# Two transformer blocks on one core: forget sums in fewer products, six banks for the memory's projections, other fillings between the heads, and neighbourhood queries ahead of the log-gates' sums

**Profiler page.** The page is one execution under the profiler, slowest core; times in us unless marked ns, Lnnn a source line. Parts: engine busy times, 40 slices in busy tenths (PEclk is TensorE's granted clock), DMA queues, the critical chain, the costliest instruction groups (busy, mean ns, idle before and its releaser), DMA issues.

```text
span 1185.3 us, 15065 instructions
## 1 busy us (share of the span) xinstructions
PE 1017.5 (86%) x6174; PEld 834.6 (70%) x6174; DVE 557.2 (47%) x850; ACT 417.3 (35%) x690; POOL 212.3 (18%) x292
## 2 busy tenths in 40 slices
PE   5899779898979877976999898888899879898976
PEld 5786669787869667844788666556678758676865
DVE  3756454343434554214544844443644423655653
ACT  4345334242333455214531222222224345212442
POOL 2500031101010133320001100000423001740002
PEclk8999989999999888988998889989899999999989
DMA  9633064465655421323004343313422242113040
GB/s 302 220 108 107 4 216 163 135 226 174 211 174 182 161 74 33 101 72 106 1 3 134 132 143 107 107 36 107 143 72 73 90 142 72 36 64 115 1 142 35
DMA packets 83801, 134.11 MB, mean 113 GB/s; under 512 B 4858, under 2 KB 42668, under 8 KB 83477
## 3 DMA queue, kind: packets, MB, share of 16 engines
q1 hardware_dynamic: 79520, 120.54, 30.8%
q0 software_dynamic: 3456, 9.13, 2.3%
q10 hardware_dynamic: 756, 3.48, 0.8%
HBM read 132.04 MB, written 1.10 MB: 112 GB/s over the span
## 4 chain that ended last, share of the span: by engine, by line
PE 64%; DVE 11%; ACT 9%; DMA 6%; issue 5%; POOL 4%; ACTq 0%; POOLq 0%; SPq 0%; DVEq 0%
PE banks L515 27%; PE banks L679 8%; PE banks L776 5%; ACT w_hi L1140 5%; PE banks L797 5%; DVE w_lo L1619 5%; PE banks L666 4%; PE banks L558 4%; PE banks L647 3%; PE banks L654 2%; PE banks L593 2%; DMA wraw<-in_w_down 2%; DVE uT_lo L1632 1%; POOL arena L2470 1%; PE banks L619 1%
## 5 line engine op out<-in xcount | busy, mean ns | idle before, releaser
L1619 DVE TENSOR_TENSOR w_lo<-wraw,w_hi 128x2048 fp32r<-128x2048 f32 (+3 forms) x75 | 176.4, 2353 | 233.6 <-ACT w_hi L1140 233.6
L1140 ACT CAST w_hi<-wraw 128x2048 fp32r<-128x2048 f32 (+3 forms) x75 | 139.4, 1859 | 214.0 <-PE banks L515 109.0
L515 PE MATMUL banks<-w_hi,uT_hi 128*128 128x512 f32 (+2 forms) x400 | 159.3, 398 | 19.8 <-DVE w_lo L1619 11.3
L515 PE MATMUL banks<-w_lo,uT_hi 128*128 128x512 f32 (+2 forms) x400 | 154.9, 387 | 0.0
L515 PE MATMUL banks<-w_hi,uT_lo 128*128 128x512 f32 (+2 forms) x400 | 154.9, 387 | 0.0
L515 PE MATMUL banks<-uT_hi,w_hi 128*128 128x256 f32 (+1 forms) x264 | 95.4, 361 | 17.7 <-DVE arena L2201 7.0
L515 PEld LDWEIGHTS banks<-w_hi,uT_hi 128*128 128x128 f32 x400 | 77.9, 195 | 35.2 <-issue 16.5
L515 PE MATMUL banks<-uT_lo,w_hi 128*128 128x256 f32 (+1 forms) x264 | 91.2, 346 | 0.0
L515 PE MATMUL banks<-uT_hi,w_lo 128*128 128x256 f32 (+1 forms) x264 | 91.0, 345 | 0.0
L515 PEld LDWEIGHTS banks<-w_hi,uT_lo 128*128 128x128 f32 x400 | 77.5, 194 | 14.3
L515 PEld LDWEIGHTS banks<-w_lo,uT_hi 128*128 128x128 f32 x400 | 78.1, 195 | 12.7
(11 more groups left out here) (264 smaller groups left out, 1924.6 us busy)
## 6 DMA issues: line engine op xcount, KB each, us to landing
wraw<-in_l_w_in SPq DMA_DIRECT2D x26, 1024.0 KB, 5.2
wraw<-in_l_w_mod SPq DMA_DIRECT2D x21, 1024.0 KB, 5.1
wraw<-in_w_up SPq DMA_DIRECT2D x12, 1024.0 KB, 6.1
wraw<-in_w_down SPq DMA_DIRECT2D x10, 1024.0 KB, 5.5
wraw<-in_l_w_out SPq DMA_DIRECT2D x8, 1024.0 KB, 5.1
wraw<-in_w_in SPq DMA_DIRECT2D x6, 1024.0 KB, 9.1
H<-in_w_down SPq DMA_DIRECT2D x6, 1024.0 KB, 5.6
H<-in_w_up SPq DMA_DIRECT2D x4, 1024.0 KB, 5.5
```

The costliest lines, as they stand in the source:

```text
L515: m = t.matmul(u.ps[:, 0:n], l[x], r[y], start=(kc + k + j == 0), stop=(kc == kparts - 1 and k == kn - 1 and j == 2))
L1140: a.copy(K.halves(name)[0], K.raw(name)).then_inc(K.sem("weights_hi"), 1)
L1619: v.tensor_tensor(lo, K.raw(name), hi.bitcast(F32), ALU.subtract).then_inc(K.sem("weights_lo"), 1)
```

**Timings so far.**

- runs of before: 1180.0, 1183.45, 1184.04 us; median 1183.45 us
- the profiled execution: 1186.65 us; its span 1185.3 us
- mean granted clock of TensorE over the span: 0.932
- PE busy: 1017.5 us, 86%
- DVE busy: 557.2 us, 47%
- ACT busy: 417.3 us, 35%
- POOL busy: 212.3 us, 18%
- moved by the DMA engines: 134.11 MB, a mean of 113 GB/s

**Reference program.**

```python
g = gates.reshape(B, T, 2, 2, MLSTM_HEADS)
ig = g[:, :, :, 0] + b_i
lf = jax.nn.log_sigmoid(g[:, :, :, 1] + b_f)
b = jnp.cumsum(fc, axis=-1)                                       # the forget sums
logw = jnp.where(causal, b[..., :, None] - b[..., None, :] + ic[..., None, :], -jnp.inf)
...
num = jnp.einsum('bhts,bhsv->bhtv', qk, vc) + ...
h = num / jnp.maximum(jnp.abs(den), jnp.exp(-m_t))[..., None]
...
hm = head_rmsnorm(jax.nn.sigmoid(mo) * merge_heads(h), h_norm, MLSTM_HEADS)
y = (jnp.concatenate([merge_heads(a), hm], axis=-1) * jax.nn.silu(z)) @ w_out
```

```python
lg = jax.nn.log_sigmoid(jnp.einsum('btdr,drk->dbtk', ga, w_gate) + b_gate) / GLA_TAU
bcum = jnp.cumsum(gc, axis=2)
att = jnp.einsum('bhtd,bhsd,bhtsd->bhts', qc, kc, decay)
```

**Patch.** A. The forget sums are built in 10 products in the place of 20. A product of `tri_u` or `tri_l` writes all four tiles of a direction at once (16 columns), and the products of `ones` write 3, 2 or 1 tiles. The columns of one direction are not adjacent in the bank: four lie together, and the next four are eight further on. B. A ring `wide` of six banks (0, 1, 2, 7, 4, 5) serves mq, `ga_rows`, mk and mv; `mrow` goes to bank 3. C. The fillings are 14 before mods 8, 16 behind head 0, and 14 behind heads 1 and 2, so that each ends with a tile. ACT's and DVE's programs follow: `ve_times_z(K, 0)` moves ahead of the second half of head 0's weights, and behind head 0 both z00.2 and z00.3 are taken out and both mo.0 and mo.1 split. D. In `te_gla` nq.0 and nq.1 run, on banks of their own, right behind the log-gates' products, ahead of `BT`; ACT and DVE take nq's four copies and the two splits that follow them (nk.0 and nk.1) ahead of BT's copies.

```diff
-def te_fm(K, name, fts, ready, t0, nt, between=None):
+def te_fm(K, name, fts, ready, t0, nt, between=None, ring=None):
...
-        for i in range(4):
-            for d in range(2):
-                if d == 0:
-                    src = [(j, "ones") for j in range(i)] + [(i, "tri_u")]
-                elif i < 2:
-                    src = [(i, "tri_l")] + [(j, "ones") for j in range(i + 1, 2)]
-                else:
-                    src = [(0, "ones"), (1, "ones"), (i, "tri_l")] + [(j, "ones") for j in range(i + 1, 4)]
-                m = te_products(K, gbp[:, i, d, :], [(K.sqc(n_), K.glog[:, j, d, :]) for j, n_ in src])
+        for d, tri, whole in ((0, "tri_u", ((1, 4, 0, 3), (2, 4, 0, 2), (3, 4, 0, 1))),
+                              (1, "tri_l", ((0, 1, 1, 2), (2, 4, 0, 2), (2, 3, 1, 2), (3, 4, 0, 1), (2, 3, 3, 4)))):
+            t.matmul(gbp[:, :, d, :], K.sqc(tri), K.glog[:, :, d, :], start=True, stop=False)
+            for o0, o1, s0, s1 in whole:
+                m = t.matmul(gbp[:, o0:o1, d, :], K.sqc("ones"), K.glog[:, s0:s1, d, :], start=False, stop=(o0, s0) == whole[-1][0::2])
         m.then_inc(K.full[u.b], 1)
-    te_fm(K, "mq", range(4), all_u, 0, 512, forget_sums)
+    wide = Ring(0, 1, 2, 7, 4, 5)
+    te_fm(K, "mq", range(4), all_u, 0, 512, forget_sums, wide)
...
-        u = te_bank(K, K.gemm.next(), ("ga_rows", d))
+        u = te_bank(K, wide.next(), ("ga_rows", d))
...
-    te_fm(K, "mk", range(4), all_u, 0, 512, lambda: te_mods(K, 6))
-    mv = te_tm_steps(K, "mv", range(4), all_u)
+    te_fm(K, "mk", range(4), all_u, 0, 512, lambda: te_mods(K, 6), wide)
+    mv = te_tm_steps(K, "mv", range(4), all_u, wide)
     te_fill(mv, 16)
     te_mods(K, 7)
-    u = te_bank(K, K.turn.next(), ("mrow",))
+    u = te_bank(K, 3, ("mrow",))
...
     te_mlstm_scores(K, 0)
-    te_fill(side, 12)
+    te_fill(side, 14)
     te_mods(K, 8)
...
-            te_fill(side, 14)
+            te_fill(side, 14 if h else 16)
     te_fill(side, 64)
...
-    nq = [te_fm_steps(K, "nq", range(4), c, none, S, S) for c in (0, 2)]
+    nq = [te_fm_steps(K, "nq", range(4), c, none, S, S, Ring(*banks)) for c, banks in ((0, (3, 6)), (2, (4, 5)))]
...
-    te_fill(nq[0], 16)
+    for steps in nq:
+        te_fill(steps, 16)
...
-    te_fill(nq[1], 16)
...
     for h in range(ML_H - 1):
         ac_mlstm_weights(K, h + 1, 0)
-        ac_side(K, 2 * h + 1)
+        ac_side(K, (1, 4, 6)[h])
         ac_mlstm_weights(K, h + 1, 1)
         if h != 1:
             ac_mods(K, 9 + h // 2)
-        ac_side(K, 2 * h + 2)
-    ac_side(K, 7)
+        for n in ((2, 3), (5,), (7,))[h]:
+            ac_side(K, n)
...
-    for ft in range(2):
-        ac_copy(K, ("nq.0", ft), K.nqT[ft], -NA_D ** -0.5)
-    ac_after(K, "nq.0")
+    for c in range(2):
+        for ft in (2 * c, 2 * c + 1):
+            ac_copy(K, (f"nq.{c}", ft), K.nqT[ft], -NA_D ** -0.5)
+        ac_after(K, f"nq.{c}")
...
-    for ft in range(2, 4):
-        ac_copy(K, ("nq.1", ft), K.nqT[ft], -NA_D ** -0.5)
-    ac_after(K, "nq.1")
...
     ve_mlstm_weights(K, 0, 0)
+    ve_times_z(K, 0)
     ve_mlstm_weights(K, 0, 1)
-    ve_times_z(K, 0)
...
-            if h < 2:
-                ve_times_z(K, 2 * h + 1)
+            if h == 0:
+                ve_times_z(K, 1)
             ve_mlstm_weights(K, h + 1, 1)
             if h == 0:
                 ve_times_z(K, 2)
                 ve_after(K, "z00.0")
-            else:
-                ve_after(K, "z00.1" if h == 1 else "mo.0")
+                ve_times_z(K, 3)
+                ve_after(K, "z00.1")
+            elif h == 2:
+                ve_after(K, "mo.0")
...
     ve_after(K, "nq.0")
+    ve_after(K, "nq.1")
...
-    ve_after(K, "nq.1")
     ve_copy(K, ("nk.0", 0), K.nkT[:, 0, :])
```

More of the change, by code:

```diff
@@ L572, in te_fm @@
             between()
-        for _ in te_fm_steps(K, name, fts, c, ready, t0, nt):
+        for _ in te_fm_steps(K, name, fts, c, ready, t0, nt, ring):
             pass
```

**Estimate beforehand.** PE was taken to bound the kernel (64% of the chain), with half clock behind long waits. Terms of −2.6 (forget sums and banks), −10.0 (fillings) and +2.0 (queries) gave −10.6, against the median 1173 us; range 1164 to 1183.

**Outcome.** Run time went down by 0.97%.

The change takes 1172.29 us, the median of five runs (1171.17 to 1175.4), against 1183.45 before: a ratio of 0.9903 with a 95% interval of 0.9884 to 0.9923. The forecast was 1173. The profiled execution took 1175.15 us, its span is 1173.8.

A forecast was written before the change was run, and what follows sets the result against it.

The forecast's parts named there:

- the bank wait of 4.75 us: PE's wait for bank 1 at 666.28, claimed hidden behind mv's first chunk and the transfer for mods 7.
- A, forecast −5.2: Forget sums and mq.1: 3.9 us from fewer products, 1.3 from less half clock; ends −3.3 to −7.2.
- B, forecast +2.6: Behind mods 7's second chunk: six banks only move PE's wait there, and half clock follows; 1.4 to 3.7 us.
- C, forecast −10.0: Among the heads: waits and half clock removed, less a longer wait at head 1's divisions; ends −11.4 and −3.8.
- 4.72: Wait at z's tile 1 (723.12), expected to fall to 1.41, saving 3.3 us plus 1.4 of half clock.
- 3.68: Wait for mo.1's low part at 778.36, expected to vanish, saving 3.7 us plus 2.5 of half clock.
- 2.65: Wait for head 1's divisions at 762.17, expected to grow to 3.55, costing 0.9 us plus 1.4 of half clock.
- D, forecast +2: GLA: BT 1.0 us sooner, but idle 6.7 ahead of attC slows attC and att2; ends −1.0 and +5.
- Waits that only move: Among the heads: the removed waits return at the divisions, the fillings bring only −3.8, total 1179 us; chance 0.18.
- Strided columns: Forget sums: writing four columns and skipping four is slow, so fewer products bring nothing, total 1178 us; chance 0.09.
- Slower by half clock: Long waits leave the clock at 0.50 for 10 us at four places, total 1190 us; chance 0.07.
- all four places: Mods 7, head 1's divisions, the last head's and attC, where half clock for 10 us would cost 5 each.

The follow-up runs named there:

- B undone: The change with mq, ga_rows, mk and mv back on the old ring's four banks and mrow on its old pair: 1170.63 us.
- A undone: The change with the forget sums again built in 20 products of 4 columns: 1175.96 us.
- C alone: The kernel before, with only the fillings and the matching ACT and DVE programs changed: 1171.08 us.
- products in the wait: The change with 30 unused products of 512 columns put on PE between the two chunks of mods 7: 1170.51 us.
- C undone: The change with the fillings and ACT's and DVE's programs put back as before: 1185.68 us, ratio to before 1.0006.
- the keys: The change with the first half of nk.0 (24 products) moved from behind att2 into the idle time ahead of attC: 1170.36 us.

**Why the prediction was right.**

**The bound.** That the bank wait of 4.75 us was hidden is shown by B undone, and the new wait at mods 7 was put at about 8 us and is 8.35. What hides it was only half seen. The prediction has the chain leave PE at mods 6, for a transfer; a second way, from the end of mq.1 through DVE and ACT, is as long, and in the change it is the chain. The forecast did not depend on which.

**A, forecast −5.2.** By the medians −3.7 twice, by the traces −5.3 against before and −3.7 against A undone. The sums take 2.33 us (2.1 to 3.3 were the ends); mq.1 regained 1.1 of its 2.6 (1.3 were taken). The size is right for the execution that was read, in which the old sums were slowest: they take 5.70 us in A undone and 4.56 in C alone, 0.11 for each of 40 instructions.

**B, forecast +2.6 with a bound of 3.7.** The price at the place named is 3.6, the upper bound. The step that failed is that it stands alone: the gates and decays gave 3.3 back, as the run with products in the wait shows. What is left is 1.7 by the median and 0.3 to 2 by the traces.

**C, forecast −10.0.** −9.4 by the trace (−12.0 against C undone, −9.9 from before to C alone); the medians give −13.4 (C undone against the change) and −13.2 (C alone against before), the latter with an interval from 9 to 16. Each wait came as worked out: 4.72 became 1.41, 3.68 and the 1.41 ahead of it are gone, 2.65 became 3.48 (3.55 forecast). The term that was too small is the half clock behind that wait: the three steps behind it take 9.5 us, and 6.7 with a short wait, so 2.9 where 1.4 were taken. Two savings that the sum left out make up about half of that: the waits for tile 2 and at the last head's divisions each came out 0.4 shorter.

**D, forecast +2.** The mechanism is right: an idle 6.73 ahead of attC (6.7 forecast) with half clock behind it, and BT sooner by about 1.2 (1.0 forecast). The price at attC and att2, taken as 2.7 to 3.0, is 2.7 in three kernels with D and 1.5 in the profiled change, where the clock came back within attC. The net is +0.3 to +1.5 in the stretch that the sum was about, and the median shows nothing (1172.74 without, 1172.29 with). Read straight from before to the change the stretch grows by 1.9, but there BT does not come sooner (18.3 against 17.9): the log-gates ran at a lower clock. That this agrees with +2 is luck.

So the sum of 1173 holds with terms that were off in both directions: C somewhat more, A somewhat less, B and D less than priced. That the sum came within 1 us is therefore partly luck; that C carries it is not. Undone one by one the parts come to 3.7 − 1.7 + 13.4 + 0.5 = 15.9 us, where all together measure 11.2; the intervals leave room for that, and no run settles it.

**The rivals.** Waits that only move: out, by both runs on C. Strided columns: out. Of the six instructions behind the first L924 pair four write in pieces of four columns, and the six take 0.66 us, 0.11 each; those of 16 columns in four pieces (L924) take 0.12 and 0.17. The unstrided ones took 0.105, and the rival needed 0.33. The rule quoted from the Trainium skill ("Advanced Engine Details and Errata", PSUM Cachelines) thus does not show for runs of four fp32 columns. Slower by half clock: the clock fell at all four places, but came back within some 3 to 8 us, and the place at the last head's divisions was there before.

**What to carry to other kernels.**

Before a wait is removed, follow the chain, and look for a second one of the same length: a wait in the shadow of other engines only moves to where they are met again, here a transfer, and takes the clock with it. Before two executions are compared over a stretch, look at the clock at its start. Let the filling work of the bounding engine end where its buffer must change hands, with the emptying instruction first in its engine's queue: that was worth 10 us and more here, for no instruction fewer. Work that fills one wait is missing as cover elsewhere, so look for the next piece (here the keys) to put into the gap.

**What the runs showed of the hardware that was not expected.**

Half clock in one place was exchanged for half clock in the next: with PE kept busy at mods 7 its clock there was 1.00, and the narrow products behind it, which had a mean of 0.82 in the change, fell to 0.51, so that 3.6 us saved became 0.2. And single executions differ ahead of any edit: in the profiled ones the forget sums, which come behind the whole first block, start between 614.7 and 624.9 us, with the same instructions before them. Spans of single executions can therefore not be compared to a few us; stretches between two marks can.
